# A third expert-weight chunk outside the ring, and a new order at the start of the layer

## The chip, the core and the metric

The kernel runs on one core of one Trainium2 chip. The time is that of the device for one execution, in microseconds (us), as the median of three runs. The core has five engines with a queue of instructions each: TensorE (PE in the profile, its weight loads PEld), VectorE (DVE), ScalarE (ACT), GpSimd (POOL) and SyncE (SP), which here only issues transfers. Sixteen DMA engines move data between HBM and the on-chip memory.

## The reference, cut to what matters

One layer of a streaming encoder for 256 prompt frames and 64 sample frames, width 1024, all in float32: RMSNorm, one input projection into q, k, v and three parts of a short convolution, window attention with sinks, the output projection, then RMSNorm and a mixture of 32 experts of which each frame uses four.

```python
h = x + concat([att, conv_out]) @ w_out
hn = rms(h, norm2_g)
logits = hn @ w_router + b_router
gates = softmax(top_k(logits, 4))
for each expert e and the rows routed to it:
    g, u = split(hn @ w_gu[e] + b_gu[e])              # 1024 -> 2 x 1024
    g = min(g, 7); u = clip(u, -7, 7)
    y = (u + 1) * (g * sigmoid(1.702 * g)) @ w_down[e] + b_down[e]
    h += gate * y
```

The experts' weights are 32 x (8 + 4) MB, 403 MB of the 420 MB that the kernel moves.

## The kernel before

**Front.** SP loads two tiles of 128 prompt frames (x tiles 0 and 1) and then w_qkv in four pieces; ScalarE's queue loads the sample tile (x tile 2, 64 frames). The tiles are normalised in the order 2, 0, 1 (NORM_ORDER): ScalarE squares tiles 2 and 1, VectorE squares tile 0 (L1352), VectorE scales (L1338), TensorE transposes (L539) into PSUM, VectorE (L1346) and ScalarE (L1125) copy into xnT. Between these TensorE multiplies the identity by itself (keep_busy, L530). The first two groups of heads are projected in two halves of the contraction (project_qk, L564). The other head groups, v (L584), the convolution parts (L682), attention (L606 to L650), the output projection (L700), the router (L719 to L751) follow, all with TensorE as the engine that the others feed.

**Experts.** They go in 16 pairs, with 64 rows for each expert of a pair (the two use two halves of TensorE's columns). An expert has 12 chunks of 1 MB: 8 of w_gu (gate_up, L827 and L829) and 4 of w_down (down, L842 and L844). The chunks lie in a ring of 16 slots (RING) that SP fills in the order of the list ORDER, one or two chunks per transfer; before it reuses a slot it waits for the counter chunk_used, which TensorE raises after each step with two chunks (one of each expert). Two chunks have places of their own outside the ring: early_chunk (expert 1, last chunk) and late_chunk (expert 30, first chunk). In the front the ring's memory holds w_qkv, w_chc, w_b and w_o, so its slots are filled as these are used up. The last of these loads is that of late_chunk (L447); the next waits for the first expert step.

**Around an expert pair j.** `pair(j)` runs the 8 steps of gate_up. In pair 0, TensorE gathers rows between steps (gather, L760: it picks the rows of an expert pair by a product of hn with a 0/1 matrix, oh or ohg) for pair 0's second half and for pair 1. At step 4 of pair 0 it turns the gates (turn_gates, L814) into PSUM bank 4, ScalarE copies them to gatesT (L1266). From pair 2 on, behind steps 1, 3 and 5 it scatters the results of pair j - 2 in six parts u (frame tile, half of the width), L868, and VectorE adds each part to x (L1618). The bias b_down enters by one more product, gatesT by b_dn, L871, for all six parts of the scatter of pair 12 (BIASED = 12), which runs within pair 14. POOL loads b_dn (L518) when the counts of rows per expert are ready (counts_ready). The semaphore counted tells that the products for the counts are done (end of ranks_last).

**End.** The last pair's down product is followed by scatter_last (L1002), the copies out (L1294, L1697) and three stores: left and right half of the prompt rows, and the sample rows in one store (L465) on SP.

## Time and profile before

| what | value |
|---|---|
| median of three runs | 1081.24 us (1081.12 to 1081.42) |
| the profiled execution | 1081.41 us |
| its span, first to last instruction | 1079.7 us |
| TensorE busy | 1028.6 us, 95% |
| VectorE, ScalarE, GpSimd busy | 318.0, 96.2, 8.3 us |
| moved | 420.29 MB, 389 GB/s over the span |

The page divides the span into 40 slices of 27 us; a digit is the busy share of a slice in tenths. The windows give busy time of each engine for a stretch, the granted clock of TensorE as a part of 2.4 GHz, the mean busy share of the 16 DMA engines, and what they moved. Busy times of TensorE are of pipelined instructions, so a mean of one is longer than the distance between two. A product of float32 tiles shows as two instructions, a transpose as one.

### The profile page before, as it was taken

To read this page: it belongs to the slowest core of one execution; us is meant where nothing else is said; L and a number is where in the kernel's file an instruction comes from. 1 tells how busy PE (TensorE), PEld (TensorE's weight loads), DVE (VectorE), ACT (ScalarE), POOL (GpSimd) and SP (SyncE) were. 2 spreads that over 40 slices of the span, in tenths; PEclk is the share of its full clock that TensorE was granted. 3 is DMA by queue.
4 is the path that set the end of the run, shared out by engine and by line. 5 is a ranking of instruction groups with operands and counts; after the bars stand their busy time and mean duration, and the time that the engine had idled before them with its cause. 6 is when DMAs were issued, how large, how long until landed. Compare 5 with 4: busy or idle time off the path is not lost.

```text
span 1079.7 us, 11678 instructions
## 1 busy us (share of the span) xinstructions
PE 1028.6 (95%) x5087; PEld 492.2 (46%) x5088; DVE 318.0 (29%) x491; ACT 96.2 (9%) x169; POOL 8.3 (1%) x20
## 2 busy tenths in 40 slices
PE   8999999999999998989898989989898989899997
PEld 6767454444444443534343534434353435344333
DVE  3533121322323232222323131323123232313243
ACT  2222040100000000000001010000000000100001
POOL 1100000000000000000000000000000000000000
PEclk9999999999999999999999999999999999999999
DMA  9950769999999999999999999999999999999996
GB/s 354 311 116 1 232 269 367 424 426 427 427 428 427 428 429 430 428 428 429 429 428 427 428 429 429 429 428 430 428 427 428 427 430 429 428 426 421 421 421 248
DMA packets 57869, 420.29 MB, mean 389 GB/s; under 512 B 22948, under 2 KB 23248, under 8 KB 29424
## 3 DMA queue, kind: packets, MB, share of 16 engines
q1 hardware_dynamic: 54816, 418.53, 93.9%
q10 hardware_dynamic: 2672, 0.81, 0.3%
q0 software_dynamic: 352, 0.55, 0.2%
q8 instruction: 20, 0.33, 0.1%
q14 instruction: 9, 0.07, 0.0%
HBM read 418.29 MB, written 1.58 MB: 389 GB/s over the span
## 4 chain that ended last, share of the span: by engine, by line
PE 68%; DMA 31%; SPq 0%; DVE 0%; issue 0%; ACT 0%; DVEq 0%
PE ps L827 34%; DMA ring<-in_w_gu_dram 28%; PE ps L760 7%; PE ps L842 6%; PE ps L682 5%; PE ps L868 3%; PE ps L700 3%; DMA ring<-in_w_down_dram 2%; PE ps L564 2%; PE ps L829 1%; PE ps L853 1%; PE ps L711 1%; PE ps L871 1%; PE ps L1002 1%; PE ps L584 1%; DMA x<-in_x_sample_dram 0%
## 5 line engine op out<-in xcount | busy, mean ns | idle before, releaser
L827 PE MATMUL ps<-ring,xT 128*64 128x512 f32 x1016 | 458.1, 604 | 33.5 <-DMA ring<-in_w_gu_dram 33.3
L829 PE MATMUL ps<-ring,xT 128*64 128x512 f32 x1024 | 461.9, 604 | 0.0
L827 PEld LDWEIGHTS ps<-ring,xT 128*64 128x64 f32 x1016 | 135.9, 139 | 307.4 <-issue 302.9
L842 PE MATMUL ps<-ring,he 128*64 128x512 f32 x480 | 214.0, 595 | 5.6 <-DMA ring<-in_w_down_dram 4.8
L844 PE MATMUL ps<-ring,he 128*64 128x512 f32 x472 | 211.2, 596 | 0.0
L1618 DVE TENSOR_TENSOR x<-ps,x 128x512 f32<-128x512 f32 (+1 forms) x84 | 54.3, 683 | 296.0 <-PE ps L868 269.2
L829 PEld LDWEIGHTS ps<-ring,xT 128*64 128x64 f32 x1024 | 137.1, 139 | 0.0
L842 PEld LDWEIGHTS ps<-ring,he 128*64 128x64 f32 x480 | 62.7, 137 | 135.8 <-issue 135.7
L760 PEld LDWEIGHTS ps<-oh,hn 128*128 128x128 f32 x720 | 89.5, 196 | 8.4 <-issue 6.0
L760 PE MATMUL ps<-oh,hn 128*128 128x128 f32 x720 | 91.5, 283 | 0.0
L1251 ACT COPY gu_sb<-ps 128x1024 f32<-128x1024 f32 x16 | 16.2, 1012 | 585.6 <-PE ps L829 585.6
L844 PEld LDWEIGHTS ps<-ring,he 128*64 128x64 f32 x472 | 61.7, 137 | 0.0
L1569 DVE TENSOR_TENSOR xT<-ps,g 128x512 f32<-128x512 f32 (+1 forms) x34 | 22.4, 660 | 100.4 <-PE ps L760 100.4
L1601 DVE TENSOR_TENSOR xT<-ge,xT 128x1024 f32<-128x1024 f32 x16 | 19.6, 1225 | 95.1 <-PE ps L844 95.1
L1577 DVE COPY gu_sb<-ps 128x1024 f32<-128x1024 f32 x16 | 19.6, 1225 | 81.4 <-PE ps L829 81.4
L853 PEld LDWEIGHTS ps<-ident,gu_sb 128*128 128x128 f32 x256 | 32.1, 210 | 13.0 <-issue 13.0
L1585 DVE TENSOR_TENSOR ge<-ps,b_guT 128x1024 f32<-128x1024 f32 x16 | 19.6, 1224 | 62.3 <-PE ps L853 62.3
L868 PE MATMUL ps<-y_hi,ohT 128*128 128x512 f32 x84 | 37.9, 451 | 0.0
L682 PE MATMUL ps<-xnT,w_chc 128*128 128x320 f32 x128 | 36.5, 438 | 0.0
L853 PE MATMUL ps<-ident,gu_sb 128*128 128x128 f32 x256 | 35.2, 290 | 0.0
L868 PE MATMUL ps<-y_lo,ohT 128*128 128x512 f32 x84 | 33.2, 396 | 0.0
L868 PEld LDWEIGHTS ps<-y_hi,ohT 128*128 128x128 f32 x84 | 15.7, 187 | 38.0 <-issue 36.3
(217 smaller groups left out, 620.1 us busy)
## 6 DMA issues: line engine op xcount, KB each, us to landing
ring<-in_w_gu_dram SPq DMA_DIRECT2D x107, 2048.0 KB, 25.8
ring<-in_w_down_dram SPq DMA_DIRECT2D x53, 2048.0 KB, 27.1
ring<-in_w_gu_dram SPq DMA_DIRECT2D x41, 1024.0 KB, 17.0
ring<-in_w_down_dram SPq DMA_DIRECT2D x19, 1024.0 KB, 27.3
w_chc<-in_w_in_dram SPq DMA_DIRECT2D x1, 4096.0 KB, 21.0
w_qkv<-in_w_in_dram SPq DMA_DIRECT2D x4, 768.0 KB, 9.5
w_b<-in_w_in_dram SPq DMA_DIRECT2D x1, 2048.0 KB, 27.9
w_o<-in_w_out_dram SPq DMA_DIRECT2D x2, 1024.0 KB, 24.7
```

The lines of the kernel that those rows point to most:

```text
L564: last = mm(ps[:, QK_BANK[i], 0:TOK], w_qkv[:, k, cols], xnT[:, k, :], start=(k == 0), stop=(k == KT - 1))
L682: last = mm(ps[:, BCH_BANK[part], 0:TOK], w[:, k, col:col + P], xnT[:, k, :], start=(k == 0), stop=(k == KT - 1))
L700: last = mm(ps[0:n, OUT_BANK[t][half], :], mixT[:, j, t0:t0 + n], w_o[:, j, half * HALF:(half + 1) * HALF], start=(j == 0), stop=(j == MIX ...
L760: last = mm(out[:, k, 0:experts * CAP], hn[:, t, tile_features(k)], marks[:, t, 0:experts, :].rearrange("p s c -> p (s c)"), start=(t == 0 ...
L827: even = mm(gu_banks(j)[0:CAP, n, :], xT[j % 2][:, k, 0:CAP], first[:, cols], start=(k == 0), stop=(k == KT - 1))
L829: odd = mm(gu_banks(j)[CAP:P, n, :], xT[j % 2][:, k, CAP:P], second[:, cols], start=(k == 0), stop=(k == KT - 1))
L842: even = mm(out[0:CAP, half, :], hid[:, f, 0:CAP], first[:, cols], start=(f == 0), stop=(f == FT - 1))
L844: odd = mm(out[CAP:P, half, :], hid[:, f, CAP:P], second[:, cols], start=(f == 0), stop=(f == FT - 1))
L853: last = nc.tensor.transpose(by_feature(banks)[:, part, f, :], gu_sb[:, features(part, f)], ident[:, :])
L868: last = mm(ps[:, half, :], ohT[:, t * P:(t + 1) * P], y[:, cols], start=(y is y_hi), stop=(y is y_lo and j != BIASED), skip_group_check=True)
L1569: return V.tensor_tensor(xT[j % 2][:, tiles, :], gathered_banks(j)[:, tiles, :], g2[:, tiles].unsqueeze(2).to_broadcast([P, n, 2 * CAP]), ...
L1618: V.tensor_tensor(x[0:m, t, cols], ps[0:m, bank, :], x[0:m, t, cols], ALU.add).then_inc(added, 1)
```

## The change

It has four parts.

1. **Start of the layer.** The sample tile is loaded by SP between x and w_qkv. ScalarE squares all three tiles, in the order 0, 1, 2, and takes the root of each at once; VectorE scales and copies all tiles; ScalarE issues its loads of small vectors ahead of that. Filler is 16, 5 and 4 products instead of 10, 3, 3 and 3. The first two head groups are projected for the four pieces of w_qkv in turn; the sample tile is turned behind the first piece, and its 64 columns of the first two pieces are made up for ahead of the third.
2. **Third chunk outside the ring.** The first chunk of expert 28 leaves the ring's order. It is loaded after late_chunk, once counted is set, in three transfers into four pieces of 512 columns: two where b_dn lies, one where gatesT lies (both now with 128 rows of room), one over the constants ones, before, head_ones and ckT, which lie together now. It is used in step 0 of pair 14.
3. **What lay there comes later.** b_dn is loaded by POOL after that step, turn_gates runs right behind it (into bank 0), ScalarE copies gatesT in pair 14. The biases go with parts 2 to 5 of the scatter of pair 12 and parts 0 and 1 of that of pair 13.
4. **Gathers and stores.** The gathers for tiles 0 and 2 of pair 0 are all done before it, some of them behind logits and ranks_last; those of pair 1 stand in two blocks behind steps 5 and 6. The sample rows are stored in two halves.

```diff
+        b_dn_room = work_region.put("b_dn_room", D, at=work_region.at - D * 4)
+        gatesT_room = work_region.put("gatesT_room", 512, at=work_region.at - NT * P * 4)
+        const_region = Region("const_region", 4 * P * 4)
+        pieces_chunk = [b_dn_room[:, 0:512], b_dn_room[:, 512:D], gatesT_room[:, :],
+                        const_region.put("const_room", 512, at=0)[:, :]]
-        BIASED = 12
+        BIASED = {PAIRS - 4: (2, 3, 4, 5), PAIRS - 3: (0, 1)}
-        EARLY_AT, LATE_AT = (1, CH - 1), (NE - 2, 0)
+        EARLY_AT, LATE_AT, PIECES_AT = (1, CH - 1), (NE - 2, 0), (NE - 4, 0)
...
+            sp.dma_start(x[0:DEC, 2, :], x_sample[0]).then_inc(x_in[2], 16)
             for k in range(0, KT, 2):
                 sp.dma_start(w_qkv[:, k:k + 2, :], in_dram[:, k:k + 2, 0:QKV]).then_inc(wqkv_in[k // 2], 16)
...
             sp.dma_start(late_chunk[:, :], rows_of(*LATE_AT, 1)).then_inc(late_in, 16)
+            sp.wait_ge(counted, 1)
+            sp.dma_start(b_dn_room[:, :], rows_of(*PIECES_AT, 1)[:, 0:D]).then_inc(pieces_in, 16)
+            for n in (2, 3):
+                sp.dma_start(pieces_chunk[n], rows_of(*PIECES_AT, 1)[:, n * 512:(n + 1) * 512]).then_inc(pieces_in, 16)
...
+            sp.wait_ge(left_out[2], 1)
+            sp.dma_start(y_sample[0, :, 0:HALF], x[0:DEC, 2, 0:HALF]).then_inc(y_stored, 16)
             sp.wait_ge(right_out[2], 1)
-            sp.wait_ge(left_out[2], 1)
-            sp.dma_start(y_sample[0], x[0:DEC, 2, :]).then_inc(y_stored, 16)
+            sp.dma_start(y_sample[0, :, HALF:D], x[0:DEC, 2, HALF:D]).then_inc(y_stored, 16)
...
-            pool.wait_ge(counts_ready, 2)
+            pool.wait_ge(chunk_used, used_up_to(*PIECES_AT))
             pool.dma_start(b_dn[:, :], b_down[0]).then_inc(b_down_in, 16)
...
+            keep_busy(6, 16)
+            turn_x(0)
+            keep_busy(6, 5)
+            turn_x(1)
+            keep_busy(6, 4)
...
-            pe.wait_ge(short_ready, 1)
-            for half in range(2):
-                pe.wait_ge(xnT_ready, 2 * (half + 1))
+            pe.wait_ge(xnT_ready, 2)
+            for piece in range(KT // 2):
+                pe.wait_ge(wqkv_in[piece], 16)
+                if piece == 2:
+                    pe.wait_ge(xnT_ready, 5)
+                    for i in range(2):
+                        project_qk(i, range(KT // 2), SEQ, TOK)
                 for i in range(2):
-                    project_qk(i, range(half * KT // 2, (half + 1) * KT // 2))
+                    project_qk(i, range(2 * piece, 2 * piece + 2), 0, TOK if piece >= 2 else SEQ)
+                if piece == 0:
+                    turn_x(2)
...
-            gather(0, 0, (0, 2), some=slice(2, 3))
-            keep_busy(3, 1)
+            gather(0, 0, (0, 2), some=slice(2, 4))
             pe.wait_ge(hT_ready, 4)
             logit_parts(1)
-            gather(0, 0, (0, 2), some=slice(3, 4))
+            gather(0, 1, (0, 2), some=slice(0, 1))
             logits(1)
-            gather(0, 1, (0, 2), some=slice(0, 2))
+            gather(0, 1, (0, 2), some=slice(1, 3))
+            keep_busy(3, 1)
             ranks_last()
+            gather(0, 1, (0, 2), some=slice(3, 4))
...
+                    if j == PAIRS - 2 and k == 0:
+                        turn_gates()
                     if j == 0:
...
+                        if k == 5:
+                            pe.wait_ge(oh_ready, 2)
+                            gather(1, 0).then_inc(gathered, 1)
+                        if k == 6:
                             pe.wait_ge(counts_ready, 2)
+                            gather(1, 1).then_inc(gathered, 1)
...
+            for t, (_, n) in enumerate(TT):
+                act.wait_ge(x_in[t], 16)
+                if t:
+                    act.wait_ge(x_sumsq, t)
+                A(junk[0:n, :], x[0:n, t, :], ACT.Square, accum_out=st[0:n, 0, t:t + 1]).then_inc(x_sumsq, 1)
+                act.wait_ge(x_sumsq, t + 1)
+                A(st[0:n, 1, t:t + 1], st[0:n, 0, t:t + 1], ACT.Sqrt, bias=eps[0:n, :], scale=1.0 / D
+                  ).then_inc(x_std, 1)
...
-                if j == 0:
-                    act.wait_ge(gates_turned, 1)
-                    nc.scalar.copy(gatesT[:, :], GT).then_inc(gatesT_ready, 1)
+                if j == PAIRS - 2:
+                    act.wait_ge(gates_turned, 1)
+                    nc.scalar.copy(gatesT[:, :], GT).then_inc(gatesT_ready, 1)
...
+            scale_x(0)
+            scale_x(1)
+            copy_xnT(0, 0)
+            copy_xnT(1, 0)
+            scale_x(2)
+            copy_xnT(0, 1)
+            copy_xnT(1, 1)
+            copy_xnT(2, 0)
```

## Rows read from the trace of the kernel before

**Rows 1.** The page, part 2: busy tenths of the DMA engines in 40 slices.
```profile
DMA  9950769999999999999999999999999999999996
```

**Rows 2.** Windows 160 to 400 us; stretch, length, busy of five engines, clock, DMA share, GB/s.
```profile
160.00:182.00 22.00, 22.00 (x118) 10.13 (x116) 2.68 (x12) 0.00 (x0) 0.52 (x1) 1.00 0.92 349
162.00:164.00 2.00, 2.00 (x16) 1.19 (x12) 0.39 (x1) 0.00 (x0) 0.00 (x0) 1.00 0.30 98
172.00:177.00 5.00, 5.00 (x30) 2.42 (x28) 1.84 (x10) 0.00 (x0) 0.23 (x1) 1.00 0.96 370
177.00:182.00 5.00, 5.00 (x30) 2.36 (x28) 0.00 (x0) 0.00 (x0) 0.29 (x1) 1.00 1.03 365
182.00:200.00 18.00, 18.00 (x95) 7.78 (x93) 3.07 (x4) 2.67 (x3) 0.00 (x0) 1.00 1.01 421
200.00:400.00 200.00, 200.00 (x1034) 90.56 (x1032) 60.23 (x76) 11.71 (x12) 0.00 (x0) 1.00 1.01 427
```

**Rows 3.** Waits of TensorE, whole run: who waited for whom, us, times, longest.
```profile
PE ps L827 <- DMA ring<-in_w_gu_dram: 33.3, 14, 2.7
```

**Rows 4.** Waits of TensorE, 930 to 1080 us, and in time order the last.
```profile
PE ps L842 <- DMA ring<-in_w_down_dram: 3.0, 4, 1.3
PE ps L827 <- DMA ring<-in_w_gu_dram: 2.7, 1, 2.7
...
1054.13 0.61 PE L842 MATMUL ps<-ring,he_last 128*64 128x512 f32 x1 [1.33 <-DMA ring<-in_w_down_dram]
```

**Rows 5.** Instructions in time order, 0 to 30 us: start, us, engine, line, operation.
```profile
2.10 4.02 PE L530 MATMUL ps<-ident 128*128 128x128 f32 x20 [2.10 <-POOL row_ids L495]
...
4.92 1.22 DVE L1352 CUSTOM_DVE_ANT_0 hn<-x 128x1024 f32<-128x1024 f32 x1 [0.91 <-DMA x<-in_x_prompt_dram]
...
7.54 1.04 ACT L1106 ACTIVATE junk<-x 128x1024 f32<-128x1024 f32 x1
...
8.47 1.15 PE L539 MATMUL ps<-ident,hn 64*128 64x64 f32 x8 [2.35 <-DVE hn L1338]
8.52 0.75 DVE L1338 TENSOR_SCALAR hn<-x,st 128x1024 f32<-128x1024 f32 x1
9.54 1.65 PE L530 MATMUL ps<-ident 128*128 128x128 f32 x6
13.10 1.05 PE L539 MATMUL ps<-ident,hn 128*128 128x128 f32 x8
14.98 8.85 PE L564 MATMUL ps<-xnT,w_qkv 128*128 128x320 f32 x32 [0.16 <-issue]
```

**Rows 6.** Window 9 to 12 us; columns as in Rows 2.
```profile
9.00:12.00 3.00, 3.00 (x17) 2.88 (x16) 1.09 (x3) 1.75 (x8) 0.00 (x0) 0.50 1.02 398
```

**Rows 7.** Instructions in time order: a short tile's transposes, and the gates' transposes.
```profile
141.83 0.71 PE L719 MATMUL ps<-ident,x 64*128 64x64 f32 x8
...
183.95 0.49 PE L814 MATMUL ps<-ident,gates 128*32 128x128 f32 x3
```

**Rows 8.** DMA issues by line: queue, count, KB each, median us from issue to landing.
```profile
ring<-in_w_gu_dram SPq DMA_DIRECT2D x107, 2048.0 KB, 25.8
w_qkv<-in_w_in_dram SPq DMA_DIRECT2D x4, 768.0 KB, 9.5
w_b<-in_w_in_dram SPq DMA_DIRECT2D x1, 2048.0 KB, 27.9
out_dram<-x SPq DMA_DIRECT2D x1, 256.0 KB, 3.8
b_dn<-in_b_down_dram POOLq DMA_DIRECT2D x1, 128.0 KB, 6.2
out_dram<-ck_nat POOLq DMA_DIRECT2D x1, 32.0 KB, 5.0
```

**Rows 9.** Chain that ended last, in time order: gathers behind steps 0 and 1.
```profile
162.90 1.37 PE ps L760 x10
167.86 1.38 PE ps L760 x10
```

More of the change, by code:

```diff
@@ L340, in hybrid_layer_kernel, with quarters @@
             n += 1 + two
-        PLACE = {EARLY_AT: early_chunk, LATE_AT: late_chunk}
-        LANDED, N_LANDED = {EARLY_AT: (early_in, 16), LATE_AT: (late_in, 16)}, [0] * RING
+        def quarters(chunk):
+            return [chunk[:, n * 512:(n + 1) * 512] for n in range(FLAT // 512)]
+        PLACE = {EARLY_AT: quarters(early_chunk), LATE_AT: quarters(late_chunk), PIECES_AT: pieces_chunk}
+        LANDED = {EARLY_AT: (early_in, 16), LATE_AT: (late_in, 16), PIECES_AT: (pieces_in, 3 * 16)}
+        N_LANDED = [0] * RING
         for n, many in LOADS + [(RINGED - 2, 1), (RINGED - 1, 1)]:
@@ L557, in sum_squares, with project_qk @@
                    ).then_inc(head_ss, 1)
[L559 removed]
+            def project_qk(i, tiles, t0=0, t1=TOK):
                 cols = slice(ATT, ATT + KV) if i == 0 else slice((i - 1) * P, i * P)
                 for k in tiles:
[L562 to L565 removed]
+                    last = mm(ps[:, QK_BANK[i], t0:t1], w_qkv[:, k, cols], xnT[:, k, t0:t1],
+                              start=(k == 0 and t0 == 0), stop=(k == KT - 1), skip_group_check=True)
                 if k == KT - 1:
                     last.then_inc(qk_done, 1)
[L570 to L572 removed]
+            pe.wait_ge(xnT_ready, 2)
+            for piece in range(KT // 2):
+                pe.wait_ge(wqkv_in[piece], 16)
+                if piece == 2:
+                    pe.wait_ge(xnT_ready, 5)
+                    for i in range(2):
+                        project_qk(i, range(KT // 2), SEQ, TOK)
                 for i in range(2):
[L574 removed]
+                    project_qk(i, range(2 * piece, 2 * piece + 2), 0, TOK if piece >= 2 else SEQ)
+                if piece == 0:
+                    turn_x(2)
             sum_squares(0)
@@ L825, in gate_up @@
                 for n in range(FLAT // 512):
-                    cols = slice(n * 512, (n + 1) * 512)
-                    even = mm(gu_banks(j)[0:CAP, n, :], xT[j % 2][:, k, 0:CAP], first[:, cols],
+                    even = mm(gu_banks(j)[0:CAP, n, :], xT[j % 2][:, k, 0:CAP], first[n],
                               start=(k == 0), stop=(k == KT - 1))
-                    odd = mm(gu_banks(j)[CAP:P, n, :], xT[j % 2][:, k, CAP:P], second[:, cols],
+                    odd = mm(gu_banks(j)[CAP:P, n, :], xT[j % 2][:, k, CAP:P], second[n],
                              start=(k == 0), stop=(k == KT - 1))
@@ L840, in down @@
                         f = FPC * m + a
-                        cols = slice(a * D + half * HALF, a * D + (half + 1) * HALF)
-                        even = mm(out[0:CAP, half, :], hid[:, f, 0:CAP], first[:, cols],
+                        even = mm(out[0:CAP, half, :], hid[:, f, 0:CAP], first[2 * a + half],
                                   start=(f == 0), stop=(f == FT - 1))
-                        odd = mm(out[CAP:P, half, :], hid[:, f, CAP:P], second[:, cols],
+                        odd = mm(out[CAP:P, half, :], hid[:, f, CAP:P], second[2 * a + half],
                                  start=(f == 0), stop=(f == FT - 1))
@@ L868, in scatter @@
                     last = mm(ps[:, half, :], ohT[:, t * P:(t + 1) * P], y[:, cols],
-                              start=(y is y_hi), stop=(y is y_lo and j != BIASED), skip_group_check=True)
-                if j == BIASED:
+                              start=(y is y_hi), stop=(y is y_lo and u not in BIASED.get(j, ())),
+                              skip_group_check=True)
+                if u in BIASED.get(j, ()):
                     last = mm(ps[:, half, :], gatesT[:, t * P:(t + 1) * P], b_dn[:, cols], start=False, stop=True,
@@ L1016, in down_last @@
                     f = FT - FPC + a
-                    cols = slice(a * D + half * HALF, a * D + (half + 1) * HALF)
-                    even = mm(Y_LAST[0:CAP, half, :], he_last[:, f, 0:CAP], PLACE[first][:, cols],
+                    even = mm(Y_LAST[0:CAP, half, :], he_last[:, f, 0:CAP], PLACE[first][2 * a + half],
                               start=False, stop=(f == FT - 1))
-                    odd = mm(Y_LAST[CAP:P, half, :], he_last[:, f, CAP:P], PLACE[second][:, cols],
+                    odd = mm(Y_LAST[CAP:P, half, :], he_last[:, f, CAP:P], PLACE[second][2 * a + half],
                              start=False, stop=(f == FT - 1))
@@ L1096, in _ @@
             rows = vec_rows
-            act.dma_start(x[0:DEC, 2, :], x_sample[0]).then_inc(x_in[2], 16)
             act.dma_start(g1[:, :], norm1_g.rearrange("l (p k) -> (l p) k", p=P)).then_inc(g1_in, 16)
@@ L1358, in _ @@
             dve.wait_ge(g1_in, 16)
-            for i in range(2):
-                copy_xnT(0, i)
-                copy_xnT(1, i)
+            copy_xnT(0, 0)
[4 more added lines that the diff above has]
+            copy_xnT(2, 0)
             dve.wait_ge(vec_turned, 2)
```

99 lines of the change are left out of this document (22 added, 77 removed).

## Prediction

> **What bounds the kernel now.** I read the page first, then the traffic by stage, then TensorE's waits, then the first 15 us in order of time. The page's line of DMA tenths [rows 1] shows two regimes. Up to the seventh slice (about 190 us) the transfer engines have empty or half empty slices, and nothing in the order of work waits for them: TensorE runs one stage after another. From there to the last slice every one is at nine tenths. The windows say the same in GB/s [rows 2]: 349 from 160 to 182 us, 421 up to 200, 427 up to 400. TensorE waits 33.3 us in 14 places for weights of the first expert product [rows 3]. So the expert stage ends when the last bytes are in, plus a tail of TensorE work behind them: the wait of 1.33 us at 1054.13 [rows 4] is the last one for a transfer, and from there TensorE runs without a gap for 17 us into the closing products.
>
> It follows that the end moves only with (a) the time at which the front of the kernel lets the weight stream start, (b) transfer time lost between that start and the end, (c) what lies behind the stream. Total bytes are unchanged. A TensorE saving inside the stream is worth nothing.
>
> **Start of the layer.** Before: TensorE does 20 instructions of filler from 2.10 to 6.12, sits idle 2.35 us until the sample tile is scaled, and then turns and fills at half the granted clock: the window from 9 to 12 us shows 0.50 [rows 6], six filler instructions take 1.65 us, and the full rate is back at 13.10, where eight transposes take 1.05 us [rows 5]. That is 0.131 us each (a float32 product is two instructions in the trace, a transpose one). The first two head groups are projected from 14.98 to 23.83 in 32 instructions, 0.277 us each [rows 5].
>
> After: 16 fillers (32 instructions), tile 0, 5 fillers, tile 1, 4 fillers. The first 20 instructions still cost 4.02 us, the other 12 + 8 + 10 + 8 + 8 = 46 cost 46 x 0.131 to 0.138 = 6.0 to 6.3 us, so projection can start at 12.3. The inputs must be there. Tile 0 was read by VectorE at 4.92; a square of 1.04, the read and root (some 0.5), reciprocal and scaling (0.15 + 0.75) end at 7.6, when the fillers end at 7.7: no idle time, and the clock stays. Tile 1 follows on ScalarE: its square started at 7.54 before, behind the roots; now the chain gives a scaled tile by 9.7, under fillers that last until 10.1. VectorE's two copies of 0.7 us are done by 12.0. The sample tile is scaled at 13.0 and is turned after the first piece, at 14.0. The x_sample load moved ahead of w_qkv on SP's queue delays each w_qkv load by one issue; the second is needed at 14.8, the last near 20.5. Its issue and the vector loads, now ahead of ScalarE's squares, lie under the wait for x. w_qkv loads land 9.5 us after issue [rows 8], so from 11 us on: covered, with some microseconds left.
>
> Cost of the projection now: 16 instructions of 256 columns at 0.277 x 256/320 = 0.22 (3.5 us), the transposes of the sample tile 0.7 us, 16 of 64 columns, 16 of 320 (4.4 us). The 64-column form with full weights is not in the trace: not under 0.089 (eight of 64 columns with half weights in 0.71 us [rows 7]) and not over the 0.131 of a 128-column one, so 1.4 to 2.1 us; I take 1.8, as loading the weights must be most of it. Sum 10.4, end at 22.7 against 23.83: **1.1 us earlier**, bounds 0.7 to 1.6 with the start's. All up to the expert stage is one chain on TensorE and shifts with it.
>
> **Stream: the third chunk and pair 0.** Before: the last loads that the front allows leave with that of the late chunk, before the first expert products. The next slot comes free when these end at 162.9 [rows 9]. There the traffic sags to 98 GB/s with a busy share of 0.30 [rows 2]. The window from 160 to 182 moves 22 x 349 = 7.7 MB; at 427 GB/s that takes 18.0 us: 4.0 us lost. Some 0.6 us belongs to the small b_dn load at 177 to 182, which is only moved to pair 14, so 3.4 us could be had. Idle time by busy share alone is (1.01 - 0.92) x 22 = 2.0 us, as a full queue shows 1.01.
>
> After: three loads (1 MB) are issued when the counts are in, at about 158, ahead of the first free slot; nothing is behind them on SP that could go before 162.9. They fill the gap until about 164.5. And pair 0 frees slots faster: releases were 4.96 us apart, of which 1.37 us is a gather of ten instructions [rows 9], which is just the time two chunks need at 421 GB/s, so the queue stayed shallow. Now the gathers of pair 1 stand behind the sixth and seventh step, and steps 0 to 4 take 3.6 to 4.1 us. Two charges: the last gathers for tiles 0 and 2 now stand between the counts and the first expert product, four instructions for 0.6 us, and one block before the logits is 0.2 us longer, so the first release comes 0.7 us later in relation and reopens some 0.3 us; rows of 2 and 4 KB instead of 8 cost 0.2 (the w_qkv stretch ran at 398 [rows 6]). Gain between 2.0 - 0.5 = 1.5 and 3.4 - 0.5 = 2.9. The windows with a full or nearly full share and yet a low rate (370, 365) are those with a shallow queue, and the next, with a deeper one, has 421 [rows 2]; so I take a value in the upper half, **2.5 us**.
>
> Here a rule speaks against the change. The w_qkv loads, 768 KB each and issued back to back, kept 398 GB/s [rows 6], so a load in a filled queue pays next to nothing for itself. The Trainium skill (DMA: Bandwidth & Descriptors, "Anatomy of one DMA — SWDGE (gpsimd) path") gives every DMA a fixed 2.0 us besides its bytes, and its rules for authors ask for 1 MiB per DMA; by that, as an estimate from that page, three pieces would cost 4.0 us more than one load, and the sum would be 3.8 - 4.0, that is 1081.4. I side with the row and keep a rival for it.
>
> **Pair 14 and 15.** The chunk that leaves the ring is the first of pair 14. Chunks before it arrive 2.45 us less early than those behind it. TensorE waits up to 2.7 us at the start of a pair [rows 3], and that much at pair 14; that shrinks to about 0.3 and covers the difference. Turning the gates (three instructions, 0.49 us [rows 7]) moves from pair 0, where it was free, into pair 14 with some 0.15 for the switch. Four bias steps stay there, two move to pair 15: no change in sum. The cover is the waits behind, 3.0 us in four places [rows 4], so 0.65 costs nothing; were they gone, it would cost 0.65. ScalarE's copy of the gates waits for them behind scaling y and is done before the first scatter. b_dn is now loaded behind the use of that chunk, on POOL's queue, with nothing behind it; the first use is three steps later, 3 x 3.6 + 1.2 = 12 us. A load of 6.2 us [rows 8] fits. Two more single loads: nothing.
>
> **Tail.** The sample rows are stored in two halves, the left under the last scatter. The final store is half as large: 256 KB took 3.8 us to landing [rows 8]. I take **0.2 us**, bounds 0 and 0.4.
>
> **Sum.** 1.1 + 2.5 + 0.2 = 3.8 us. The profiled execution took 1081.41 (span 1079.7), so it would take 1077.6; the median before is 0.17 lower, so 1077.4. The bounds add to 2.2 and 4.9: 1076.3 to 1079.0.
>
> **Rivals.**
> 1. *The clock falls again at the start.* If tile 0 comes later than the fillers last, TensorE idles as at 6.12 and three microseconds at half rate cost 1.6: 1079.0. For it: the fillers and tile 0 end within 0.2 us of each other. Against: the idle stretch was 2.35 us, not a few tenths. 0.12.
> 2. *The stream gains only little.* Each piece pays a start of its own (even a store of 32 KB took 5.0 us to landing [rows 8]), the first expert product is late, and the low rates stay: 0.7 us instead of 2.5, 1079.2. This is the mechanism of the page named above, priced by rows. For: full busy share with 365 GB/s. Against: the window at 98 GB/s has room whatever the rest does. 0.10.
> 3. *TensorE becomes the bound in pair 14.* Its wait there is nearly used up; if turning gates and waiting for their copy cost over 3 us, the rest goes to the end. 4.5 us would give 1079.1. 0.03.
> 4. *The stream recovers more,* since a deep queue holds 427 up to 200 us: another 1.5 us, 1075.9. 0.10.
> 5. *Slower: b_dn comes too late.* If POOL's load stands behind all that SP has queued, it lands after 25.8 us like a ring load [rows 8], TensorE stands 13.8 us before the third scatter, 2.4 of it covered: 1088.8. It costs from 14.4 us to landing on. Against it: the load issued on POOL at 16.5, with SP's queue full (w_b 27.9 us), landed in 5.0 [rows 8]. 0.04.
>
> My forecast has 0.61. A measurement of this kernel tells some 0.2% (2.2 us) from no change, so the borders are 1079.1 and 1083.4. Faster: forecast 0.61, rivals 1 and 4, together 0.83, and a little of 2: 0.84. Same: rest of 2 and 3: 0.12. Slower: 0.04. The range reaches from rival 4 past rivals 1 and 2: 1075.9 to 1079.4.
>
> **What would show it.** Projection starting near 12.3 and ending near 22.7, with no window at 0.50. No window under 350 GB/s from 158 to 200 us; the first release near 162.5. TensorE's wait at pair 14 gone or under 1 us, b_dn landed in 6 to 8 us, the last wait for a transfer near 1050.4, and about 25.5 us from there to the end as before. I am wrong if TensorE idles before its first transpose, if traffic sags after the pieces, or if the scatters of pair 14 wait.

## The result, and the profile after

| what | before | after |
|---|---|---|
| median of 12 runs each, taken in turns on one chip | 1081.18 us (1079.33 to 1083.92) | 1079.69 us (1078.32 to 1080.52) |
| the profiled execution | 1081.41 us | 1078.32 us |
| its span | 1079.7 us | 1076.6 us |
| TensorE busy | 1028.6 us | 1028.6 us |

The ratio is 0.9984, with a 95% interval of 0.9977 to 0.9992: 1.5 us faster by the medians. Later the changed kernel was run again in 11 executions (median 1079.39), beside 28 of the kernel before (median 1081.78). All 23 executions of the changed kernel have a mean of 1079.6; the means of the kernel before lie between 1081.4 and 1081.7 in the five sets of runs used here. So the change is worth about 2 us. The forecast was 3.8, and the median of 1079.69 us lies above its range of 1075.9 to 1079.4 (that of the later 11 runs, 1079.39, just inside).

The profiled execution after is the fastest of its 12. Comparing it with the profiled execution before gives 3.1 us, which looks as if the forecast had nearly held. That reading is a trap: much of what follows is about it.

The page of the kernel after, part 2: DMA tenths and GB/s in 40 slices.

```profile
DMA  9960779999999999999999999999999999999996
GB/s 348 279 156 1 245 273 406 426 426 427 428 427 427 429 428 429 428 429 429 429 429 429 429 429 429 427 429 429 428 429 429 429 429 428 427 419 419 422 421 243
```

The sixth slice, 6 in [rows 1], is 7, and the third, 5 there, is 6. The windows of the kernel after (stretch, length, busy of PE, PEld, DVE, ACT, POOL, granted clock, DMA share, GB/s), against [rows 2] and [rows 6]:

```profile
9.00:12.00 3.00, 3.00 (x26) 2.87 (x25) 1.72 (x4) 0.07 (x1) 0.00 (x0) 1.00 1.02 401
160.00:182.00 22.00, 22.00 (x107) 8.12 (x104) 2.69 (x12) 0.00 (x0) 0.00 (x0) 1.00 0.99 396
162.00:164.00 2.00, 2.00 (x12) 0.96 (x13) 0.42 (x1) 0.00 (x0) 0.00 (x0) 1.00 1.04 362
182.00:200.00 18.00, 18.00 (x104) 9.34 (x104) 3.07 (x4) 2.29 (x2) 0.00 (x0) 1.00 1.01 426
```

The clock is at its full level from 9 to 12 us, where it was at half. The sag at 162 to 164 is gone (362 GB/s for 98), and from 160 to 182 us 396 GB/s stand for 349: 22 x 47 = 1.03 MB more, 2.4 us of stream.

The start, TensorE's instructions in time order (start, us, engine, line, operation), against [rows 5]; L575 is the first product behind the projection:

```profile
2.10 5.61 PE L545 MATMUL ps<-ident 128*128 128x128 f32 x32 [2.10 <-POOL row_ids L510]
7.54 1.05 PE L553 MATMUL ps<-ident,hn 128*128 128x128 f32 x8
...
11.39 1.99 PE L582 MATMUL ps<-xnT,w_qkv 128*128 128x256 f32 x8
13.31 1.09 PE L553 MATMUL ps<-ident,hn 64*128 64x64 f32 x8
14.34 8.09 PE L582 MATMUL ps<-xnT,w_qkv 128*128 128x256 f32 x40
22.26 0.70 PE L575 MATMUL ps<-qk_sq,head_ones 128*128 128x320 f32 x2
```

TensorE waits for nothing between 2.10 and the projection. The three pieces, and the first slot of the ring that comes free, from SP's queue:

```profile
156.62 0.33 SPq L459 DMA_DIRECT2D b_dn_room<-in_w_gu_dram  x1
156.99 0.43 SPq L461 DMA_DIRECT2D gatesT_room<-in_w_gu_dram  x1
157.46 0.43 SPq L461 DMA_DIRECT2D const_room<-in_w_gu_dram  x1
...
161.88 0.81 SPq L415 DMA_DIRECT2D ring<-in_w_gu_dram  x2
```

TensorE's last waits, in time order, against [rows 4]:

```profile
920.33 0.61 PE L865 MATMUL ps<-ring,he 128*64 128x512 f32 x1 [0.34 <-DMA ring<-in_w_down_dram]
937.50 0.61 PE L851 MATMUL ps<-b_dn_room,xT 128*64 128x512 f32 x1 [0.30 <-DMA ring<-in_w_gu_dram]
948.30 0.61 PE L851 MATMUL ps<-ring,xT 128*64 128x512 f32 x1 [1.98 <-DMA ring<-in_w_gu_dram]
1050.58 0.61 PE L865 MATMUL ps<-ring,he_last 128*64 128x512 f32 x1 [1.30 <-DMA ring<-in_w_down_dram]
```

The wait at the start of pair 14 (937.50) is 0.30 us. The last wait ends at 1050.58, where the forecast had 1050.4. DMA issues, with KB each and us from issue to landing:

```profile
b_dn_room<-in_w_gu_dram SPq DMA_DIRECT2D x1, 512.0 KB, 6.2
gatesT_room<-in_w_gu_dram SPq DMA_DIRECT2D x1, 256.0 KB, 6.5
const_room<-in_w_gu_dram SPq DMA_DIRECT2D x1, 256.0 KB, 7.9
out_dram<-x SPq DMA_DIRECT2D x2, 128.0 KB, 4.1
b_dn<-in_b_down_dram POOLq DMA_DIRECT2D x1, 128.0 KB, 6.6
```

### The profile page after: what moved, and what is told of

Its sections match the earlier page's. It is cut to its first block, busy times and chain, and to the rows that moved or that the text cites. A ratio compares the mean times of both kernels' runs of the same rounds, so it can differ in the third digit from the quotient of the medians.

```text
span 1076.6 us, 11732 instructions
## 1 busy us (share of the span) xinstructions
PE 1028.6 (96%) x5115; PEld 494.2 (46%) x5116; DVE 317.6 (30%) x490; ACT 95.9 (9%) x163; POOL 8.3 (1%) x20
## 3 DMA queue, kind: packets, MB, share of 16 engines
HBM read 418.29 MB, written 1.58 MB: 390 GB/s over the span
## 4 chain that ended last, share of the span: by engine, by line
PE 69%; DMA 30%; issue 0%; SPq 0%; DVE 0%; POOL 0%; DVEq 0%; POOLq 0%
PE ps L851 34%; DMA ring<-in_w_gu_dram 28%; PE ps L784 7%; PE ps L865 6%; PE ps L706 5%; PE ps L891 3%; PE ps L724 3%; DMA ring<-in_w_down_dram 2%; PE ps L582 2%; PE ps L853 1%; PE ps L876 1%; PE ps L545 1%; PE ps L735 1%; PE ps L895 1%; PE ps L1016 1%; PE ps L608 1%
```

## How the runs are compared

To see which term was missed, each profiled execution is cut at fixed events. **E** is the start of the first product behind the projection, **F** the issue of late_chunk's load, **L** the start of the last pair's first down product, **S** the span. From E to F all of them take 129.1 us. L - F measures the weight stream, free of what the start did. From L the copies out begin after 19.9 to 20.0 us (T, the start of VectorE's last two copies), in every kernel; S - T is the way of the last store. The table lists the events that carry the argument; the last column is the mean of all timed runs, with its standard error. The runs came in five sets on more than one chip, each with the kernel before among them; the mean of that kernel was 1081.35 to 1081.74 from set to set.

| kernel | E | F | L | L - F | S - T | mean of timed runs |
|---|---|---|---|---|---|---|
| before | 23.67 | 152.75 | 1054.13 | 901.38 | 5.57 | 1081.42 ± 0.37 (12) |
| e10, the kernel before again | 23.62 | 152.70 | 1054.05 | 901.35 | 5.58 | 1080.95 ± 0.27 (12) |
| e5, before with split store | 23.64 | 152.73 | 1053.44 | 900.71 | 5.86 | 1081.94 ± 0.29 (11) |
| e13, before with late gates | 21.89 | 150.97 | 1052.29 | 901.32 | 5.61 | 1081.70 ± 0.40 (12) |
| e4, before with one chunk less | 22.12 | 151.21 | 1049.62 | 898.41 | 5.71 | 1078.78 ± 0.46 (10) |
| e12, new start alone | 22.12 | 151.21 | 1052.17 | 900.96 | 5.96 | 1080.68 ± 0.28 (12) |
| e7, new start and late gates | 22.49 | 151.58 | 1053.59 | 902.01 | 5.99 | 1081.93 ± 0.30 (12) |
| after | 22.26 | 151.34 | 1050.58 | 899.24 | 6.05 | 1079.67 ± 0.17 (12) |
| e0, the kernel after again | 21.90 | 150.98 | 1049.80 | 898.82 | 7.03 | 1079.48 ± 0.24 (11) |
| e2, after without third chunk | 22.68 | 151.77 | 1052.52 | 900.75 | 7.13 | 1081.09 ± 0.12 (11) |
| e3, after with old gathers | 22.25 | 151.33 | 1051.03 | 899.70 | 7.10 | 1079.67 ± 0.16 (11) |
| e6, left half by POOL | 23.39 | 152.47 | 1052.08 | 899.61 | 6.10 | 1079.13 ± 0.23 (11) |
| e11, after without bias | 22.57 | 151.65 | 1051.12 | 899.47 | 6.86 | 1079.48 ± 0.27 (12) |
| e1, after with one store | 22.85 | 151.93 | 1050.96 | 899.03 | 5.89 | 1078.66 ± 0.40 (6) |
| e9, the same again | 22.20 | 151.28 | 1050.39 | 899.11 | 5.79 | 1078.61 ± 0.26 (12) |
| e8, one store, fewer fillers | 21.26 | 150.35 | 1049.66 | 899.31 | 7.12 | 1078.33 ± 0.36 (11) |
| e14, the same again | 21.56 | 150.65 | 1049.21 | 898.56 | 5.67 | 1077.21 ± 0.31 (5) |

Executions of one kernel spread over 1.3 to 5.5 us (1079.33 to 1083.92 for the kernel before in its first 12), so a single profile tells where the time of that execution lay, and only the means tell what a kernel is worth.

## The experiments

### The kernel after once more (e0)

No edit.

> The changed kernel as it is, once more, beside the kernel before. The profiled execution of it gained 3.1 us over that of before, the medians differ by 1.5. Theory (its parts are start 1.4 us earlier, stream 2.1 us shorter, final stores 0.45 us longer, and the rest is the rate of the stream, which differs between executions of one kernel): the trace shows the same projection end (22.4 us) and the same last issue of the front (151.3), but the last wait for a transfer later than 1050.6, by about 1 us, with 427 GB/s or a little less between. Median 1.5 to 3.0 below before. Rival (the change gives time back in the stream in every run): the median again 1.5 below before or less, and the wait at the same place as in the first profile.

Measured: median 1079.39, ratio 0.998 (0.9971 to 0.9989). Its profile has the window from 160 to 182 us at 392 GB/s and the last wait at 1049.80, 0.8 us earlier than the first profile, yet the same span within 0.2 us, because S - T is 7.03 for 6.05. So the tail is where this execution lost what it had gained. The expectation had the last wait some 1 us later than in the first profile, and that missed.

### One store of the sample rows (e1, e9)

```diff
-            sp.wait_ge(left_out[2], 1)
-            sp.dma_start(y_sample[0, :, 0:HALF], x[0:DEC, 2, 0:HALF]).then_inc(y_stored, 16)
             sp.wait_ge(right_out[2], 1)
-            sp.dma_start(y_sample[0, :, HALF:D], x[0:DEC, 2, HALF:D]).then_inc(y_stored, 16)
+            sp.wait_ge(left_out[2], 1)
+            sp.dma_start(y_sample[0], x[0:DEC, 2, :]).then_inc(y_stored, 16)
```

> The changed kernel with the sample rows stored in one transfer, as before. Theory (three stores in a row on SP, of which the last is issued 0.4 us later and lands no sooner, cost what the traces show, 25.57 against 26.0 us from the last wait to the end): 0.45 us faster than the changed kernel, and 25.6 us from the last wait to the end. Rival (the prediction's: the half-sized last store is cheaper): 0.2 us slower than the changed kernel.

> The changed kernel with the sample rows stored in one transfer, once more, for more runs. Theory: 0.8 to 1.2 us under the changed kernel (1079.5), so near 1078.5, and the stretch from VectorE's last two copies to the end 5.6 to 6.0 us instead of 6.0 to 7.1. Rival (the store makes no difference): 1079.5.

Measured: medians 1078.51 (6 runs; ratio 0.9971, 0.9959 to 0.9983) and 1078.74 (12 runs; ratio 0.9978, 0.9969 to 0.9986). The 18 runs have a mean of 1078.6, against 1079.6 of 23 runs with the split: **the split store costs 1.0 us in the kernel after**, with a standard error of 0.3, where the forecast had it gain 0.2. SP's queue in e0, from 1070 us:

```profile
1069.98 1.33 SPq L478 DMA_DIRECT2D out_dram<-x  x1
1071.35 0.96 SPq L480 DMA_DIRECT2D out_dram<-x  x1
```

and the windows at its end:

```profile
1074.00:1075.00 1.00, 0.00 (x0) 0.00 (x0) 0.00 (x0) 0.00 (x0) 0.00 (x0) 0.50 0.39 90
1075.00:1076.00 1.00, 0.00 (x0) 0.00 (x0) 0.00 (x0) 0.00 (x0) 0.00 (x0) 0.50 0.05 8
1076.00:1077.00 1.00, 0.00 (x0) 0.00 (x0) 0.00 (x0) 0.00 (x0) 0.00 (x0) 0.50 0.00 0
```

SP's waits of the same run:

```profile
SPq L71 <- DMA out_dram<-x: 2.3, 1, 2.3
```

The issue of the left half alone occupied SP for 1.33 us, and the second waited for it: it went out 1.58 us behind T, where the last store goes out 1.30 us behind T in the profile after and 1.31 in e9. That delay of 0.3 us is the smaller part. From the issue of the last store to the end of the span, e0 took 5.45 us and the profile after 4.75, but the single store 4.27 in the profile before and 4.48 in e9. Landing takes no less for half the bytes: the last 128 KB landed 4.3 us after their issue in the profile after and 5.1 in e0, the 256 KB after 3.8 in [rows 8]. And behind the last bytes (8 GB/s at 1075) the core waits on for their completion. In these profiles bytes are not what the end waits for, and halving them brought nothing.

### No third chunk (e2)

```diff
-        for at in (EARLY_AT, LATE_AT, PIECES_AT):
+        for at in (EARLY_AT, LATE_AT):
...
-            sp.wait_ge(counted, 1)
-            sp.dma_start(b_dn_room[:, :], rows_of(*PIECES_AT, 1)[:, 0:D]).then_inc(pieces_in, 16)
-            for n in (2, 3):
-                sp.dma_start(pieces_chunk[n], rows_of(*PIECES_AT, 1)[:, n * 512:(n + 1) * 512]).then_inc(pieces_in, 16)
```

> The changed kernel without the third chunk: expert 28's first chunk is in the ring again and nothing is loaded behind the wait for the counts; start, gathers, gates, biases and stores as changed. Theory (the third chunk fills the gap between the late chunk and the first release, about 2 us): the sag in the traffic at 160 to 164 us is back, and the time is 1.5 to 2.1 us above the changed kernel, near that of before. Rival (the faster releases of pair 0 are what the stream gained, the chunk is worth little): less than 0.7 us above the changed kernel.

Measured: median 1081.28, ratio 0.9992 (0.9983 to 1.0001). Its windows:

```profile
160.00:182.00 22.00, 22.00 (x105) 7.83 (x102) 2.69 (x12) 0.00 (x0) 0.00 (x0) 1.00 0.91 358
162.00:164.00 2.00, 2.00 (x12) 1.03 (x12) 0.42 (x1) 0.00 (x0) 0.00 (x0) 1.00 0.44 90
```

The sag is back. **The third chunk is worth 1.5 us**: 1081.1 - 1079.6 by the means, with a standard error of 0.2, and L - F is 900.75 against a mean of 899.2 for the kernels with it. This is the core of the change.

### The old order of the gathers (e3)

```diff
-            gather(0, 0, (0, 2), some=slice(2, 4))
+            gather(0, 0, (0, 2), some=slice(2, 3))
+            keep_busy(3, 1)
...
+                            pe.wait_ge(oh_ready, 2)
+                            gather(1, 0, some=slice(0, 1))
+                        if k == 1:
...
+                            gather(1, 0, some=slice(1, 2))
...
-                        if k == 5:
-                            pe.wait_ge(oh_ready, 2)
-                            gather(1, 0).then_inc(gathered, 1)
-                        if k == 6:
-                            pe.wait_ge(counts_ready, 2)
-                            gather(1, 1).then_inc(gathered, 1)
```

> The changed kernel with the gathers in the order of before (the gates still turned in pair 14). Theory (with the third chunk in the queue, the pace of releases in pair 0 hardly matters): 0 to 0.6 us slower than the changed kernel, first release some 0.3 us earlier. Rival (the faster releases carry the gain): 1.0 us or more slower, with windows under 400 GB/s from 172 to 182 us as in the kernel before.

Measured: median 1079.62, ratio 0.9983 (0.9974 to 0.9992), mean 1079.67 against 1079.6. The window from 160 to 182 us is at 396 GB/s, as in the kernel after. In the profile L - F is 899.70, some 0.5 more, and the times don't show it. Faster releases of slots in pair 0 are worth 0 to 0.5 us.

### One chunk less in the stream (e4)

The kernel before, where the first chunk of expert 28 isn't loaded: step 0 of pair 14 reads late_chunk for it, so the results of the rows of expert 28 are not those of the reference.

```diff
         ORDER.remove(LATE_AT)
+        ORDER.remove((NE - 4, 0))
...
-        PLACE = {EARLY_AT: early_chunk, LATE_AT: late_chunk}
+        PLACE = {EARLY_AT: early_chunk, LATE_AT: late_chunk, (NE - 4, 0): late_chunk}
```

> The kernel before, but the first chunk of expert 28 is never loaded: pair 14 reads expert 30's first chunk in its place (so the output of expert 28 is not the reference's). Measures what one chunk out of the saturated stream is worth at the end. Theory (the end is the last byte plus a fixed tail, so all of a chunk's transfer time counts): 2.45 us faster than before, 1 MB at 428 GB/s. Rival (TensorE becomes the bound once its wait at pair 14 is used up): 1 us faster or less. Where the third chunk gave some 1.8 us, the difference to 2.45 is the part of it that did not fit the gap.

Measured: median 1079.18, ratio 0.9977 (0.9967 to 0.9986); by the means 2.9 less than the kernel before (1081.69 in the same set), and L - F falls from 901.2 to 898.4, 2.8. So a chunk's worth of stream (1 MB at 427 GB/s is 2.5 us) comes out at the end in full: the stream is the bound in the kernel before, in pair 14 too. The third chunk brings 1.5 of these 2.8. Its gap was not wholly empty before (98 GB/s in [rows 2]), which may be the rest; no run separates that.

This run also held a surprise at the other end, told below with the start.

### The split store alone (e5), and its left half by POOL (e6)

e5 is the kernel before with the split of the store; e6 the kernel after, with

```diff
-            sp.wait_ge(left_out[2], 1)
-            sp.dma_start(y_sample[0, :, 0:HALF], x[0:DEC, 2, 0:HALF]).then_inc(y_stored, 16)
...
+            pool.wait_ge(left_out[2], 1)
+            pool.dma_start(y_sample[0, :, 0:HALF], x[0:DEC, 2, 0:HALF]).then_inc(left_stored, 16)
```

> The kernel before with only the store of the sample rows split in two. Theory (the split is what the change gave back): 1.2 us slower than before, from the last copies of VectorE to the end 7.0 us instead of 5.6, the second SP store issue at 1.3 us and the last landing over 5 us after issue. Rival (the prediction's): 0.2 us faster. Second rival (the split hurts only in the changed kernel): no difference.

> The changed kernel, with the left half of the sample store issued by POOL, so that SP again issues two stores, the last of them half as large. Theory A (the loss is that two small stores stand behind each other in SP's queue): the tail is 5.6 us from VectorE's last copies, 1.2 us less than in the changed kernel, and the time is near 1078.4. Theory B (the loss is in the 2 KB rows of the last store themselves): the tail stays near 7.0 us and the time at 1079.5.

Measured: e5 median 1082.21, ratio 1.0005 (0.9996 to 1.0014), S - T 5.86 for 5.58: in the old kernel the split costs some 0.3 us (1081.94 against 1081.69 by the means, with an error of 0.3), and no gain shows. Its expectation of 1.2 us and a tail of 7.0 missed. Its left half kept SP for 1.74 us, longer than e0's, and the tail was still short, so a long issue alone doesn't make a long tail. e6 median 1079.31, ratio 0.9975 (0.9966 to 0.9984), mean 1079.1, S - T 6.10: between split (1079.6) and single store (1078.6). Its last half went out 1.31 us behind T and the span ended 4.79 us later. Whether the loss comes from the queueing in SP or from the small rows of the store is not settled by it, nor why it is larger in the new kernel.

### The start, with and without late gates (e7, e12, e13)

e7 is the kernel after with e1's, e2's and e3's edits together: what remains is the new start and the later turning of gates. e12 takes the latter back too:

```diff
-        BIASED = {PAIRS - 4: (2, 3, 4, 5), PAIRS - 3: (0, 1)}
+        BIASED = {PAIRS - 4: (0, 1, 2, 3, 4, 5)}
...
-            pool.wait_ge(chunk_used, used_up_to(*PIECES_AT))
+            pool.wait_ge(counts_ready, 2)
...
-                    if j == PAIRS - 2 and k == 0:
-                        turn_gates()
```

e13 is the kernel before with the late gates and nothing else.

> Of the change only the new start (and the gates turned and biases added late, which should cost nothing): no third chunk, gathers and store as before. Theory: projection ends 1.2 to 1.4 us earlier than in the kernel before, the front's last load is issued as much earlier, and the end follows: 1.4 us faster than before. Rival (what the start gains is lost in the stream): within 0.5 us of before.

> Of the change only the new start; gates and biases stay early, ring, gathers and store as before. Theory (the earlier run with the start alone lost its gain because it also turned the gates late and TensorE had no wait left at its end): 0.75 us under the kernel before, the mean difference of the projection's ends over the profiles (22.5 against 23.3), and a wait of 1.3 us is there again before the last pair's first down product. Rival (a start gained is lost in the stream): no difference, and again 902 us from the front's last load to that product.

> The kernel before with only the gates turned late, b_dn loaded late and the biases split over pairs 14 and 15. Theory (0.65 us more work for TensorE in pair 14 is covered by waits of 3.0 us in sum behind it): no difference to before within 0.5 us, waits of some 2.3 us left. Rival (it costs, as the earlier run with start and late gates suggests): 0.7 us or more slower, no wait left before the last pair's first down product.

Measured: e7 median 1081.71, ratio 1.0003 (0.9995 to 1.0012); e12 1080.58, ratio 0.9995 (0.9987 to 1.0004); e13 1081.54, ratio 1.0003 (0.9994 to 1.0012). By the means against the kernel before in the same set, the new start alone brings 1081.50 - 1080.68 = 0.8 us, with a standard error of 0.3; with the late gates beside it nothing is left (1081.93 against 1081.69), where 1.4 us had been expected; and the late gates alone cost 0.2, with an error of 0.4. None of the three can be told from no change by its ratio.

Why the start brings less than its profile promised is seen in e13, whose start is the old one. TensorE's first instructions there:

```profile
2.10 4.64 PE L530 MATMUL ps<-ident 128*128 128x128 f32 x20 [2.10 <-POOL row_ids L495]
7.97 1.09 PE L539 MATMUL ps<-ident,hn 64*128 64x64 f32 x8 [1.23 <-DVE hn L1338]
8.99 0.94 PE L530 MATMUL ps<-ident 128*128 128x128 f32 x6
...
13.20 8.85 PE L564 MATMUL ps<-xnT,w_qkv 128*128 128x320 f32 x32 [0.16 <-issue]
21.89 0.70 PE L556 MATMUL ps<-qk_sq,head_ones 128*128 128x320 f32 x2
```

and its window from 9 to 12 us:

```profile
9.00:12.00 3.00, 3.00 (x28) 3.00 (x28) 1.33 (x2) 1.74 (x8) 0.00 (x0) 1.00 1.03 407
```

With the same code as in [rows 5], TensorE idles 1.23 us instead of 2.35, the clock stays at its full level where [rows 6] has 0.50, six filler instructions take 0.94 us instead of 1.65, and the projection is done at 21.89, earlier than in the kernel after (22.26). e4 shows the same (22.12); in before, e5 and e10 the clock falls to its half level (23.67, 23.64, 23.62). The forecast counted the half-clock stretch of one execution as a fixed cost; of five starts of this kind two did not have it. The mean E of the five is 22.99.

The new start varies too, by its first block. e6's:

```profile
2.10 6.74 PE L547 MATMUL ps<-ident 128*128 128x128 f32 x32 [2.10 <-POOL row_ids L510]
```

The 32 filler instructions take 5.26 (e0) to 6.74 us, 5.61 in the first profile. Over ten profiles with this block E is 21.90 to 23.39, with a mean of 22.47. So the start is worth about 0.5 us by the profiles and 0.8 by e12, neither far outside the noise.

### Fewer fillers (e8, e14)

As the filler block outlasts the input (tile 0 is scaled at 6.9 us, the block ends at 7.4 to 8.8), it can be cut. With one store:

```diff
-            keep_busy(6, 16)
+            keep_busy(6, 12)
...
-            keep_busy(6, 5)
+            keep_busy(6, 3)
...
-            keep_busy(6, 4)
+            keep_busy(6, 3)
```

> A version meant to beat both: the changed kernel with one store of the sample rows and with 12, 3 and 3 fillers at the start instead of 16, 5 and 4. Tile 0 was scaled at 6.9 us in the changed kernel and waited for the fillers until 7.5. Theory (the start is bound by fillers, not by the norm): projection ends about 1 us earlier than with 16, 5, 4 (21.5 in place of 22.5), and the median is 0.9 us under that of the kernel with one store. Rival (without cover the clock falls to half): projection ends at 23 or later, no gain.

> The version with one store of the sample rows and 12, 3 and 3 fillers, once more, for more runs. Theory: projection ends near 21.3 us again and the median is 1078.0 to 1078.5, 0.3 to 1.2 us under the kernel with one store and 16, 5 and 4 fillers. Rival (the fillers' gain comes only in some executions, where the clock rises early): projection end between 21.3 and 23.5, median at 1078.7.

Measured: e8 median 1078.42, ratio 0.9973 (0.9963 to 0.9983); e14 1077.44 of 5 runs, ratio 0.9963 (0.995 to 0.9976). In the profiles E is 21.26 and 21.56, 0.9 and 0.6 earlier than e9's (22.20) and earlier than all ten with 16, 5 and 4 fillers (21.90 to 23.39). The mean of the 16 runs is 1078.0 against 1078.6 with one store and all fillers; the standard error of this difference is 0.4, and in the set that had both (e8 and e9) it is 0.3, so what the fillers bring is not shown by the times. The version beats both kernels: **one store and fewer fillers, 1078.0, is the best found**, 1.6 us under the kernel after and some 3.5 under the kernel before.

### The kernel before again (e10), and no bias products (e11)

e10 has no edit; e11 is the kernel after with `BIASED = {}`: the bias b_down is left out of the result, and with it six products in pairs 14 and 15.

> The kernel before once more, for its profile. Theory: its projection ends either near 22.1 us (clock stays) or near 23.7 (clock halved after the idle stretch before the first transposes), depending on the execution; the tail behind VectorE's last copies is again 5.6 to 6.0 us, and from the front's last load to the last pair's first down product it is 900.7 to 901.4 us. Rival (the profile shown first is typical in all): 23.7 and 901.3 again.

> The changed kernel without the twelve instructions that add the down-projection biases (that part of the output is left out): 6.4 us less work for TensorE in pairs 14 and 15. Theory (in some executions the clock falls behind the wait in pair 14, and the one wait left of 1.3 us is not enough cover): median 0.3 to 0.6 us under the changed kernel, waits for transfers behind pair 14's of several us in sum, time from the front's last load to the last pair's first down product at most 899. Rival (TensorE is never the bound): no change of the median, and the same 899.2. Second rival (TensorE is the bound in most executions): 1 us or more faster.

Measured: e10 median 1081.07, ratio 0.9995 (0.9985 to 1.0005): a kernel against itself. e11 1079.51, ratio 0.9986 (0.9977 to 0.9995), mean 1079.5 as the kernel after. TensorE's waits from 915 us on, in e11:

```profile
PE ps L851 <- DMA ring<-in_w_gu_dram: 4.7, 5, 2.0
PE ps L865 <- DMA ring<-in_w_down_dram: 4.1, 5, 1.3
```

and in the kernel after:

```profile
PE ps L851 <- DMA ring<-in_w_gu_dram: 2.3, 2, 2.0
PE ps L865 <- DMA ring<-in_w_down_dram: 1.6, 2, 1.3
```

Work taken off TensorE turns into waits, 8.8 for 3.9 us, and the end doesn't move. The expectation of 0.3 to 0.6 us missed. TensorE is just under the stream in the last two pairs, not over it.

How little is between them shows in other profiles. In e1, e6, e7, e8, e9 and e14 TensorE has no wait at L, and in each of these six the granted clock fell to its half level for some three microseconds between 947 and 1011 us. In after, e0, e2 and e3 it didn't, and the wait at L is 0.97 to 1.31 us. (It fell in e5, e11, e12 and e13 too, and they kept the wait at L: e11 has less work there, and the other three fell behind the wait of 2.7 us at the start of pair 14 and lack the wait of some 2 us near 948 instead.) First e1's wait ahead of the fall, then e1's window from 949 to 953 us, then the same window of the kernel after:

```profile
948.50 0.61 PE L850 MATMUL ps<-ring,xT 128*64 128x512 f32 x1 [2.13 <-DMA ring<-in_w_gu_dram]
949.00:953.00 4.00, 4.00 (x14) 1.52 (x12) 0.00 (x0) 0.00 (x0) 0.00 (x0) 0.57 1.03 434
949.00:953.00 4.00, 4.00 (x20) 1.56 (x18) 0.00 (x0) 0.00 (x0) 0.00 (x0) 1.00 1.05 442
```

Six instructions fewer in four microseconds, some 1.2 us of work at 0.2 us each, are about what the wait at L held. With the third chunk L - F is no longer for it (898.56 to 899.61 with the fall, 898.82 to 899.70 without). So TensorE's slack in the last two pairs of the kernel after is about one such fall.

## Why the prediction was wrong

By terms, forecast against measured:

| term | forecast | measured | from |
|---|---|---|---|
| start | -1.1 | -0.5 to -0.8 | E over 5 and 10 profiles; e12 |
| stream | -2.5 | -2.0 | L - F: 901.2 in before, e5, e10 and e13; 899.1 in the eight with the third chunk and the new gathers |
| store | -0.2 | +1.0 | e1 and e9 against after and e0 |
| sum | -3.8 | -1.5 to -1.8 | -1.5 by the first medians, -2.0 by pooled means |

**The bound was read rightly.** The last wait for a transfer decides, at 1050.58 against a forecast of 1050.4, and e4 and e11 confirm it from both sides: a chunk less moves the end of the kernel before by its full time, TensorE work less doesn't move that of the kernel after.

**The step that failed most is the tail.** It costed the smaller last store by its bytes: "256 KB took 3.8 us to landing", hence a little less for half of it. It put nothing on the losing side (bounds 0 and 0.4). The runs showed a loss of 1.0 us (e1, e9): with a single store the medians are 1078.51 and 1078.74, inside the range. The step priced the halved bytes but neither the added issue on the queue that the last store leaves from, worth some 0.3 us in e0, nor anything in the time from issue to completion, which grew for half the bytes (4.27 us to the end of the span before, 4.75 after, 5.45 in e0). A hint stood in [rows 8]: 32 KB took 5.0 us where 256 KB took 3.8, though from another queue and in full traffic. The prediction used that row for rival 2 and not here.

**The start term was a third to a half too large.** Its arithmetic of the new side was good: projection from 11.39 (forecast 12.3) to 22.4 (22.7), no idle time, clock at the full level. What failed is the other side, 23.83 taken as the cost of the old start. It is the outcome of an execution in which the clock fell; in others of the same code it didn't. The new start ends 0.5 us earlier by the means and is free of that fall in all ten profiles.

**The stream term** was 0.5 us too large, within its bounds of 1.5 to 2.9. Its parts: 1.5 for the third chunk, 0 to 0.5 for the gathers, which the prediction had not split. The deep queue did arrive early: 426 GB/s at 182 to 200 us for 421. The first profiled pair of executions alone would give 2.1.

**The rivals.** Rival 1, the clock falling at the new start, was seen in no profile, though the time of the first fillers varies by 1.5 us. Rival 2, a stream that gains only 0.7, fell: 2.0, and 1.5 for the third chunk alone. The Trainium skill (DMA: Bandwidth & Descriptors, "Anatomy of one DMA — SWDGE (gpsimd) path") gives 2.0 us fixed for each DMA, there for DMAs from GpSimd, while these left from SP; that would have eaten the third chunk's gain, as an estimate from that page. The trace doesn't agree for loads queued back to back: the three pieces landed 6.2, 6.5 and 7.9 us after their issues at intervals of 0.4 us, while the windows hold 362 and 396 GB/s. For the last store, which nothing follows and the end waits for, the same section of the Trainium skill puts most of the fixed part into the wait for the write to be confirmed. That agrees with e0: the traffic is over by about 1075, the core's last wait lasts 2.3 us and the span ends at 1076.8. Rival 3, TensorE as the bound in pair 14, came near without costing: the wait at L is gone in e1, e6, e8, e9 and e14, where the clock fell, at an unchanged L - F. Only e7, without the third chunk, may show it: no wait at L and an L - F of 902.01, for 900.96 in e12 without the late gates. Rival 4 didn't come. Rival 5 fell: b_dn landed in 6.6 us, from POOL's own queue. (The row of 5.0 us that the prediction held against it is a store, not a load.)

**What reading one pair of profiles would have hidden.** Between the first two profiled executions lie 3.1 us: start 1.4 (E), stream 2.1 (L - F), tail -0.5 (S - T). By that the forecast had missed by 0.7. The runs say 1.5 to 2.0, since the kernel after was profiled in its fastest execution, with a shorter tail (6.05) than in four of its relatives with the split (6.86 to 7.13).

**What stays open.** Why the split store costs 1.0 us behind the new kernel and some 0.3 behind the old one; whether the two issues on one queue or the size of the rows is at work in it, beside the 0.3 us by which the last store leaves later in e0; and why the same single store needed 7.12 us in e8, where 5.57 to 5.99 is the rule (e14, the same kernel, has 5.67). What sets off the fall of the clock at the old start wasn't tried; the profiles show only that it came with idle stretches of 1.64, 1.78 and 2.35 us ahead of the first transposes and not with 1.23 and 1.48. Nor was it tried what lets the clock fall late in the kernel in some executions and not in others.

## What to carry to other kernels

Where a transfer stream is the bound, look for the stretch in which it runs dry for want of room, and find room that is dead by then: what is loaded there comes off the end, here 1.5 us for 1 MB, even in three pieces. At the very end of a kernel, count issues and completions, not bytes: one late store was better here than two halves on the same queue. And when a term of a forecast is a stretch at a reduced clock or an idle stretch at the start, it may be a draw of one execution: look at further profiles before it goes into the sum at its full size.

## What the runs showed of the hardware that was not expected

The same code gets a different clock at the start from one execution to the next: 1.00 in e13 and e4, and 0.50 to 0.57 from 9 to 12 us in before, e5 and e10, worth 1.5 to 1.8 us at E. Late in the kernel it is the same: 0.57 from 949 to 953 us in e1, 1.00 in the kernel after. The first block of 32 identical filler instructions takes 5.26 to 6.74 us. SP needs 0.54 us in the profile after, 1.33 in e0 and 1.74 in e5 to issue the same 128 KB store of 64 rows. And the way of the last stores is not constant: S - T differs by 1.0 us between two executions of the kernel after, and SP's last wait for a store by up to 2.5 us between profiles (0.4 in e5, 2.9 in e8).
